# Reordered routing, gather and embedding work in a one-core decoder layer with a mixture of experts

**Profile.** How to read it: one execution, slowest core, us unless ns; L and a number is a source line. 1 busy time by engine, 2 the same in 40 slices (tenths; PEclk the granted TensorE clock), 3 DMA queues, 4 the chain that set the end, 5 groups by cost and what they waited for, 6 DMA issues and landing times.

```text
span 1459.1 us, 20359 instructions
## 1 busy us (share of the span) xinstructions
PE 1388.7 (95%) x7202; PEld 1036.5 (71%) x7202; DVE 830.6 (57%) x1390; ACT 606.6 (42%) x1028; POOL 183.8 (13%) x128
## 2 busy tenths in 40 slices
PE   6999999999999999999996989999989999999998
PEld 5888777677777767787885555676476757675787
DVE  5502355565747486757667564558255925674674
ACT  4404244544434444213112453447145724455452
POOL 1002111211111100001000112121202201220000
PEclk9999999999999999999997999999999999999999
DMA  6212211211111212745426999999999999998441
GB/s 230 66 30 65 73 37 44 65 51 59 59 55 47 102 51 83 244 120 196 179 102 229 388 410 419 387 357 416 419 388 367 419 420 374 386 418 359 163 173 58
DMA packets 104487, 310.34 MB, mean 213 GB/s; under 512 B 14129, under 2 KB 53553, under 8 KB 78129
## 3 DMA queue, kind: packets, MB, share of 16 engines
q1 hardware_dynamic: 89536, 276.76, 49.7%
q0 software_dynamic: 7776, 16.79, 3.2%
q10 hardware_dynamic: 7056, 15.21, 2.7%
HBM read 283.03 MB, written 37.22 MB: 219 GB/s over the span
## 4 chain that ended last, share of the span: by engine, by line
PE 78%; DVE 10%; DMA 8%; ACT 3%; issue 2%; DVEq 0%; SPq 0%; ACTq 0%; POOLq 0%
PE k_bank L611 26%; PE k_bank L2342 9%; PE k_bank L2375 7%; PE k_bank L2417 6%; DMA k_ring<-w_expert_in 6%; PE k_bank L1570 6%; PE k_bank L1556 6%; DVE k_lo L886 4%; PE k_bank L718 3%; PE k_bank L743 2%; PE k_bank L731 2%; PE k_bank L2208 2%; PE k_bank L1593 1%; PE k_bank L2149 1%; PE k_bank L2140 1%
## 5 line engine op out<-in xcount | busy, mean ns | idle before, releaser
L611 PE MATMUL k_bank<-a_hT,a_wA 128*128 128x512 f32 x1344 | 332.6, 401 | 0.0
L611 PEld LDWEIGHTS k_bank<-a_hT,a_wA 128*128 128x128 f32 x1344 | 247.8, 188 | 84.9 <-issue 33.7
L886 DVE TENSOR_TENSOR k_lo<-k_ring,k_hi 128x1024 fp32r<-128x1024 f32 x190 | 219.9, 1219 | 30.6 <-ACT k_hi L878 29.9
L878 ACT CAST k_hi<-k_ring 128x1024 fp32r<-128x1024 f32 x190 | 186.8, 1057 | 36.9 <-DMA k_ring<-w_expert_in 26.4
L2342 PE MATMUL k_bank<-k_hi,e_x 128*128 128x512 f32 x576 | 186.8, 399 | 7.9 <-DVE k_lo L886 7.8
L309 POOL TENSOR_TENSOR a_wA<-k_stream,a_wA 128x1024 fp32r<-128x1024 f32 x31 | 76.3, 2461 | 470.6 <-ACT a_wA L324 470.6
L2342 PEld LDWEIGHTS k_bank<-k_hi,e_x 128*128 128x128 f32 x576 | 109.5, 190 | 34.7 <-issue 7.4
L2342 PE MATMUL k_bank<-k_lo,e_x 128*128 128x512 f32 x288 | 113.3, 393 | 0.0
L1843 POOL DMA_INDIRECT d_ys<-e_y,e_idx_y x27 | 69.8, 2584 | 215.3 <-DVE e_y L2046 142.3
L2375 PE MATMUL k_bank<-k_hi,e_h 128*128 128x512 f32 x288 | 95.0, 401 | 0.0
L1570 PE MATMUL k_bank<-m_o,m_m 128*128 128x512 f32 x384 | 93.5, 396 | 0.5 <-POOL m_o L1317 0.2
(11 more groups left out here) (315 smaller groups left out, 2057.5 us busy)
## 6 DMA issues: line engine op xcount, KB each, us to landing
k_ring<-w_expert_in SPq DMA_DIRECT2D x124, 1024.0 KB, 22.2
k_ring<-w_expert_out SPq DMA_DIRECT2D x62, 1024.0 KB, 22.7
k_stream<-w_in SPq DMA_DIRECT2D x36, 512.0 KB, 3.9
k_stream<-x SPq DMA_DIRECT2D x16, 512.0 KB, 4.0
d_gates<-k_stream ACTq DMA_DIRECT2D x32, 256.0 KB, 2.0
k_stream<-d_gates SPq DMA_DIRECT2D x16, 512.0 KB, 4.8
p_ys<-d_ys SPq DMA_DIRECT2D x8, 1024.0 KB, 5.8
k_stream<-w_out SPq DMA_DIRECT2D x8, 512.0 KB, 5.5
```

The source lines that it names most:

```text
L611: ins = nc.tensor.matmul(to[:, :], a, b, start=(first and i == 0), stop=(last and i == len(operands) - 1))
L878: keep["nc"].scalar.copy(keep["hi"][:, high_slot(h, j), :], keep["ring"][slot_of(G)][:, j % 2, :]).then_inc(keep["w_hi"], 1)
L886: ns.tensor_tensor(keep["lo"][slot_of(G)][:, j % 2, :], keep["ring"][slot_of(G)][:, j % 2, :], keep["hi"][:, high_slot(h, j), :].bitcast(F ...
```

**Timings so far.**

- median of 3 runs: 1460.85 us (1457.43 to 1461.0)
- the profiled execution's own time: 1460.85 us
- its span: 1459.1 us
- granted TensorE clock, mean: 0.986
- TensorE busy: 1388.7 us, 95%
- VectorE busy: 830.6 us, 57%
- ScalarE busy: 606.6 us, 42%
- GpSimd busy: 183.8 us, 13%
- moved by DMA: 310.34 MB, mean 213 GB/s

**Task.**

```python
x = x + merged @ w_out[i]
h2 = rms_norm(x, norm_ffn[i])
# top-1 of 4 groups, then top-2 of 8 experts; exact sparse dispatch of h2's rows
x = x + hierarchical_moe(h2, w_group_router[i], b_group_router[i], w_expert_router[i], b_expert_router[i],
                         w_expert_in[i], w_expert_out[i])
gate = jax.nn.sigmoid(rms_norm(x, norm_ple[i]) @ w_ple_gate[i])
x = x + gate * (p[i] @ w_ple_proj[i])
```

**Patch.** It moves work within and between engines, and computes the same. In the last tile of the routing ScalarE copies the turned tile ahead of the square; the gain's multiply goes from VectorE (a tile of its own, `gained`) to GpSimd, in place in `hn`; `enter` of the tile before goes behind the last `choose`; `first_blocks` goes ahead of `first_rows`; and `keep_order` goes from ahead of the second `keep_x1` of tile 6 to behind its `gather_acc`. In the experts, the copy of the first block's next row numbers, and the wait for them, go behind four weight casts. In the embedding, the loads of four x1 tiles are issued together ahead of the wait for the last scatter, the work between the last block's steps is in another order, and `high(0)` goes behind the last two `keep_embedding`. The semaphore `w_pool` is renamed `by_pool`.

```diff
@@ blocks_of_units
-        dve.wait_ge(scaled, 2)
+        dve.wait_ge(h2_done, TT)
@@ gpsimd, merge_and_route
         nc.gpsimd.iota(cols[:, :], [[1, NCOL]], base=0, channel_multiplier=0, allow_small_or_imprecise_dtypes=True).then_inc(cols_set, 1)
+
+        pool.wait_ge(ssq_done, TILES + TT)
+        nc.gpsimd.tensor_tensor(hn, x1[:, (TT - 1) % 2], gain[:, :], ALU.mult).then_inc(by_pool, 1)
 
@@ scalar, merge_and_route
             act.wait_ge(x1_done, 2 * t + 2)
+            if t == TT - 1:
+                keep_turned(t)
             if t >= 1:
                 act.wait_ge(h2_out, 16 * t)
...
             if t == TT - 1:
-                keep_turned(t)
-                act.wait_ge(scaled, 2)
-                nc.scalar.activation(hn, gained, ACT.Copy, scale=rstd[:, t:t + 1]).then_inc(h2_done, 1)
+                act.wait_ge(by_pool, 2)
+                act.wait_ge(scaled, 1)
+                nc.scalar.activation(hn, hn, ACT.Copy, scale=rstd[:, t:t + 1]).then_inc(h2_done, 1)
@@ vector, merge_and_route
             if t >= 1:
                 choose(dve, link, t - 1)
-            if t == ORDER_TILES + 1:
-                keep_order(dve)
             keep_x1(t, 1)
             scale(t)
             norm(t)
             if t >= 1:
                 gather_acc(dve, link, t - 1)
+                if t == ORDER_TILES + 1:
+                    keep_order(dve)
                 place(dve, link, t - 1)
                 enter(dve, t - 1)
@@
         place(dve, link, t - 1)
-        enter(dve, t - 1)
         scale(t, scaled)
         dve.wait_ge(scaled, 1)
         choose(dve, link, t)
-
-        nc.vector.tensor_tensor(gained, x1[:, t % 2], gain[:, :], ALU.mult).then_inc(scaled, 1)
+        enter(dve, t - 1)
         place(dve, link, t)
         enter(dve, t)
         blocks_of_units(dve, link)
         keep_tables(dve)
+        first_blocks(dve, link)
         first_rows(dve, link)
-        first_blocks(dve, link)
@@ sync, experts_and_embedding
         sp.wait_ge(freed, GRAN0[NU])
-        def load_xs(t):
-            sp.dma_start(xs[:, t % XR], token_rows(dr["x1"], t)).then_inc(x_in[t % XR], 16)
-
-        load_xs(0)
+        for t in range(XR):
+            sp.dma_start(xs[:, t], token_rows(dr["x1"], t)).then_inc(x_in[t], 16)
...
         sp.wait_ge(all_out, 1)
         for t in range(XR):
-            if t >= 1:
-                load_xs(t)
             load_ys(t)
@@ scalar, experts_and_embedding: high_x
+            for work, numbers in between:
+                work(numbers)
 
             act.wait_ge(rows_kept, 2)
             nc.scalar.copy(idx_x[:, :], rows[:, 0, bass.ds(g + 1, 1)]).then_inc(idx_set, 1)
-            for work, numbers in between:
-                work(numbers)
@@ the last unit (vector: the same with low_p and low_embed)
-                step(last, kind_of(u), None, [(high_p, range(4)), (high_embed, range(PK))])
-                high_embed(range(PK, PK + 2))
+                step(last, kind_of(u), None, [(high_p, range(2)), (high_embed, range(PK + 2)), (high_p, range(2, 4))])
@@ scalar, the embedding
         square(0)
-        for i in range(10, 2 * TT - 2):
-            keep_embedding(i)
-        high(0)
-        for i in range(2 * TT - 2, 2 * TT):
+        for i in range(10, 2 * TT):
             keep_embedding(i)
         for t in range(TT + 1):
-            if 1 <= t < TT:
+            if t < TT:
                 high(t)
```

More of the change, by code:

```diff
@@ L958, in merge_and_route @@
     uraw_in, gate_in = keep["up_in"], keep["gate_in"]
-    w_pool = sem("w_pool")
+    by_pool = sem("by_pool")
     u_hi = sem("u_hi"); u_split = sem("u_split")
@@ L993, in merge_and_route @@
     spread = at("spread", 199.5, [P, 2, NBLK])
-    gained = at("gained", 172, [P, D])[:, :]
     g_tmp = sb("g_tmp", G8); g_exp = sb("g_exp", G8); g_w = sb("g_w", [P, TT]); e_exp = sb("e_exp", [P, TT]); e_sum = sb("e_sum", [P, TT])
@@ L1239, in w_ready @@
         if g == W_POOLED:
-            eng.wait_ge(w_pool, 1)
+            eng.wait_ge(by_pool, 1)
         else:
@@ L1316, in _ @@
         pool.wait_ge(hi, OPARTS + W_POOLED + 1)
-        nc.gpsimd.tensor_tensor(w_part(1, W_POOLED), w_raw(W_POOLED), w_part(0, W_POOLED).bitcast(F32), ALU.subtract).then_inc(w_pool, 1)
+        nc.gpsimd.tensor_tensor(w_part(1, W_POOLED), w_raw(W_POOLED), w_part(0, W_POOLED).bitcast(F32), ALU.subtract).then_inc(by_pool, 1)
         pool.wait_ge(m_done, 2 * KT)
@@ L1821, in _ @@
                 sp.wait_ge(o_out[t % XR], 16 * (t // XR + 1))
-                load_xs(t + XR)
+                sp.dma_start(xs[:, t % XR], token_rows(dr["x1"], t + XR)).then_inc(x_in[t % XR], 16)
         for i in range(XR):
@@ L2082, in _ @@
             else:
-                step(last, kind_of(u), None, [(low_p, range(4)), (low_embed, range(PK))])
-                low_embed(range(PK, PK + 2))
+                step(last, kind_of(u), None, [(low_p, range(2)), (low_embed, range(PK + 2)), (low_p, range(2, 4))])
         link = Chain(dve, dve_step, keep["dve_steps"])
```

**After the run.** The edit cost 1.3% of the run time.

The change makes the kernel slower: 1478.4 us median (1478.01 to 1480.01) against 1459.49, a ratio of 1.0133 with a 95% interval of 1.0115 to 1.015, or about 19 us. The median before is now that of four executions. The profiled execution took 1476.2 us with a span of 1474.5, against 1459.1 before; since it is 2.2 us quicker than its kernel's median, and the one before 1.4 us slower than its own, the two traces show 15.4 of the 19 us.

What follows compares the result with a forecast made beforehand. TensorE's output projection up to 776 us, then routing and the weight stream until about 1,320, then TensorE's gate matmuls were taken to set the end; 4.0 + 1.5 - 0.5 + 0.8 = 5.8 us gave 1466.5 us, range 1461.5 to 1471.

Steps and rivals of the forecast that it cites:

- The wait for the expert order: At TensorE's ranks of tile 5: the later order copy halts TensorE about 4 us, half clock costs some 1.5.
- The second gather: At the experts' second gather: row index behind four casts, 3.90 us, most of it hidden by the weight stream.
- The routing chain: In the last tile's routing: earlier turn, multiply on GpSimd and first_blocks in a wait's place shorten it by about 0.5 us.
- The last block's step: At the end, in the embedding: an earlier scatter, together with earlier x1 loads, wins back up to 1.2 us.
- The early x1 loads: At the end, in the embedding: earlier loads of x1, together with the earlier scatter, win back up to 1.2 us.
- The late high parts: Before the gate: high(0) after the last embedding copies puts two copies and VectorE's subtractions ahead of it, plus 1.8 us.
- the sum for the last stretch: At the kernel's end: plus 1.8 us before the gate, less the x1 and scatter gains, net plus 0.8 us.

**Why the prediction was wrong.**

It gave the right direction and 5.8 us; the measured loss is about 19 us, a ratio of 1.0133 (1.0115 to 1.015). (From the 1460.85 us known then, 5.8 us give 1466.65, not 1466.5.) The main cause is that the change makes TensorE wait for small results in two places ahead of and at the start of the expert stage, and the weight stream that follows does not make up for either. Putting the copy of the expert order behind a tile's norm costs 0.55% alone, 7 to 8 us; putting the second gather's row numbers behind four weight casts costs 0.39% alone, 4 to 6 us. The last 130 us lose most of what remains. In the traces of the whole change, 9.0 us are there by the end of the expert stage and 6.4 arise behind it.

**The wait for the expert order: right, and sized a little low.** The prediction put it at 4.0 us of halt and 1.5 us of half clock. The halt measured 4.10 us. The eighteen matmuls behind it took 6.59 us instead of 4.34, so 2.25 us went to the clock (granted 0.50 from 768 to 772 us), and the ranks ahead of these took some 0.5 us more as well; the first weight load went out 6.98 us later instead of 5.5. That this delay is kept to the end was right too: with this part alone the kernel took 1466.3 us.

**The second gather: the single term that failed most.** The prediction saw that the row numbers would be 3.9 us later, let the weight stream hide most of it, since the DMA engines were busy all the time, and put nothing into the sum for it. But that stream goes only as far as its ring of 13 slots, and TensorE empties the slots. With this part alone, TensorE waited 7.73 us for the gathered rows instead of 2.76, and the DMA engines were busy for 0.65 of the stretch from 820 to 840 us instead of 0.96. A busy stream was read as a stream with work to spare; SyncE's own waits, 17.7 us for one free slot in the kernel before and 24.4 with this part, said that it had nothing left that it could issue just there. The time came out at 1465.75 us, 4 to 6 us slower. How much of that comes from the dry queue and how much from TensorE's own 5 us of extra halt was not separated: from 840 to 1300 us of the kernel before, TensorE was busy for 431.4 of 460 us and the DMA engines for 0.99 of the time, so neither had much left to catch up with.

**The routing chain: no gain.** The prediction took off 0.5 us, although it said that the weight loads do not hang on this chain. Alone, these edits gave 1461.88 us, a ratio of 1.0005 (0.9989 to 1.002). GpSimd's multiply held a tiny product of VectorE for 1.59 us instead of 0.16, until its own end. The Trainium skill says so on the page "SBUF — State Buffer", section "Who interferes with whom": a VectorE instruction with two inputs in SBUF contends with a GpSimd instruction that reads SBUF. The trace agrees: the instruction before it, with one input, took 0.16 us beside the same multiply.

**The last block's step: the sign was wrong.** The prediction counted an earlier scatter as a gain. In fact the casts that now stand ahead of two copies need the embedding's weights, and with this part alone ScalarE waited 4.05 us for `w_ple_proj`, with the copies behind it; TensorE then stood idle for 3.31 us. Alone this costs 0.22% (0.10 to 0.33). The rows that would have told were there: in the kernel before, the load of `w_ple_proj` was issued at 1310.5 us and landed 20.1 us later, at 1330.6, while ScalarE was done with its first two copies at 1326.9.

**The early x1 loads: no gain, and probably a loss.** They were to win time back. Alone they cost 0.20% (0.02 to 0.38), or 0.9 us by the medians: with them the sums' load landed 6.13 us after its issue instead of 5.22, and the halt behind it left twelve embedding matmuls at 4.19 us instead of 2.78. In the changed kernel that load took 4.9 us and no such halt followed, so why these loads cost time where they do stays open.

**The late high parts: right in the trace, except for the clock.** The gate was to begin 1.8 us later, and began 1.9 us later with this part alone. The granted clock then fell to 0.58, which cost another 1.6 us in that execution; in the changed kernel the same halt was followed by a granted clock of 1.0. The time of the run with this part alone does not separate it from none (0.10%, -0.05 to 0.25).

So the sum for the last stretch, 0.8 us (1.8 less 1.0 of the hoped for 1.2), was as far off as the gather's term: 6.4 us in the trace of the changed kernel, and as the sum of the three parts alone 0.52% or 7.6 us, 4.2 by the medians. In the changed kernel's trace the 6.4 are 3.0 of later embedding matmuls, 1.6 in these matmuls, which ran at half clock at first, and 1.8 of later gate.

**What to carry to other kernels.**

A DMA queue that is busy is no buffer against a late consumer when its transfers wait for slots that the consumer frees: read what the issuing engine waits for, and for how long, before a delay is called hidden. Before a small copy is moved behind longer work on its engine, find who waits for it: here 0.4 us of copying, moved by 6.7 us, stopped TensorE for 4.1 and cost 7 to 8. In a list of work on one in-order engine, an item that needs a transfer holds up every item behind it, however ready those are: here two copies stood 4.05 us behind such an item.

**What the runs showed of the hardware.**

Halts of nearly the same length had different prices. TensorE stood idle for 3.31 us ahead of the embedding matmuls in the run with the last step alone, and the next 84 matmuls took 19.35 us at a granted clock of 1.0. In the changed kernel it stood idle for 3.32 us at the same place, the granted clock was 0.50 from 1347 to 1352 us, and the same 84 took 22.19 us. Windows of the run with the last step alone, and then of the changed kernel (from and to, length, then busy time of PE, PEld, DVE, ACT, POOL, granted clock, DMA share, GB/s):

```profile
1332.00:1336.00 4.00, 0.69 (x5) 0.41 (x4) 3.87 (x6) 3.79 (x7) 0.00 (x0) 1.00 0.97 390
1336.00:1340.00 4.00, 4.00 (x18) 3.31 (x19) 2.41 (x3) 2.41 (x4) 1.13 (x1) 1.00 0.66 270
```

```profile
1347.00:1352.00 5.00, 4.92 (x12) 3.86 (x13) 2.15 (x4) 1.70 (x3) 1.13 (x1) 0.50 0.98 397
```

The halt of 2.53 us ahead of the gate shows the same: with the late high parts alone the granted clock was 0.58 from 1363 to 1367 us behind it, and in the changed kernel 1.00 from 1376 to 1380. So the loss behind a halt could not be foretold from the halt's length alone here; what decides it these runs do not show.
